# Chunk preparation of an RWKV-7 layer: decay sums during the value projections, key norms spread by TensorE, diagonal grams ahead of the gates, corner products among projections

## The diff under test

Five things. (1) The scan of the decay sums and the exponentials of them move ahead, between the value projections. (2) The key norms (8 heads x 512 tokens) no longer go through DRAM to be copied to the 64 partitions of each head; TensorE multiplies them by a 0/1 matrix, four products per layer. (3) The diagonal grams stand ahead of the first gate projection `pg0`, and so does the bonus; VectorE drains the second half of the grams, ScalarE the first. (4) The corner products stand between the `tg` projections, and no longer among the grams of the chunks. (5) SyncE's queue loads up to the chunk asked for by `rg3` before it sends the inverses to DRAM (it was up to `tg1`).

```diff
@@ jobs
+            if c == 0:
+                job("kss", "kss_sqrt", 1)
+            if c == 2:
+                for i in range(CW):
+                    job(f"nb{i}", "kk_scaled", 1 + i)
...
+        for x, ready in ((0, "corner_ready"), (1, "corner_kept")):
+            for e in range(2):
+                job(f"dg{x}{e}", ready, 1)
+        for i in range(CW):
+            job(f"bs{i}", "bonus_ready", 1 + i)
         for c in range(CW):
             job(f"pg{c}", "pg_ready", 1 + c)
...
@@ layer_sync
-            load_chunks(0, FIRST["pu"] + 1)
-            after("kk_unit", 2)
-            inc(sp.dma_start(norm_dram, key_norm), "kn_stored", 16)
-            after("kn_stored", 16)
-            for e in range(2):
-                inc(sp.dma_start(X1[RW_D * e:RW_D * e + RW_D, :, :],
-                                 norm_dram.rearrange("(c e) t -> e c t", e=2)[e].unsqueeze(0).broadcast_to([RW_D, CW, T])), "kn_spread", 16)
-            load_chunks(FIRST["pu"] + 1, FIRST["pg"] + 1)
+            load_chunks(0, FIRST["pg"])
             for n in range(0, NT, 2):
-                if n > 0:
-                    load_chunks(FIRST["pg"] + 1, FIRST["pg"] + 2)
-                after("dg_ready", n // 2 + 1)
+                after("dg_ready" if n == 0 else "dg_kept", 1)
...
-            load_chunks(FIRST["pg"] + 2, FIRST["tg"] + 2)
+            load_chunks(FIRST["pg"], FIRST["tg"])
@@ layer_tensor
-            project("v")
+            feature_job("v0", FIRST["v"])
...   (kss)
+            feature_job("v1", FIRST["v"] + 1)
+            feature_job("v2", FIRST["v"] + 2)
+            after("kk_unit", 3)
+            for c in range(CW):
+                o = open_bank(f"nb{c}")
+                full(nc.tensor.matmul(o, of_head[:, c * P:c * P + P], key_norm, start=True, stop=True))
+            feature_job("v3", FIRST["v"] + 3)
             project("pu")
-            feature_job("pg0", FIRST["pg"])
...   (dg)
-            feature_job("pg1", FIRST["pg"] + 1)
...   (bs)
+            feature_job("pg0", FIRST["pg"])
+            feature_job("pg1", FIRST["pg"] + 1)
             feature_job("pg2", FIRST["pg"] + 2)
...
             project("rg")
-            project("tg")
+            feature_job("tg0", FIRST["tg"])
+            feature_job("tg1", FIRST["tg"] + 1)
+            after("inv_spread")
+            after("corner_ready")
+            after("corner_kept")
+            corner_products("zp", lambda at, i: zt[at, i, SUB:STEP], lambda at, i: tt[at, i, :], 1)
+            feature_job("tg2", FIRST["tg"] + 2)
+            corner_products("zc", lambda at, i: tt[at, i, :], lambda at, i: zt[at, i, SUB:STEP], 0)
+            feature_job("tg3", FIRST["tg"] + 3)
@@ layer_scalar
+                    if (name, c) == ("v", 0):
+                        inc(nc.scalar.activation(key_norm, bank("kss")[0:RW_H, :], ACT.Sqrt), "kss_sqrt")
+                    if (name, c) == ("v", 2):
...
+                        after("g_sum")
+                        nc.scalar.activation(e_end[:, :, :], X2[:, :, STEP - 1:T:STEP], ACT.Exp, scale=DECAY)
+                        inc(nc.scalar.activation(X1[:, :, :], X2[:, :, :], ACT.Exp, scale=-DECAY, bias=con("off", 1)), "exp_minus")
+                    if (name, c) == ("v", 3):
+                        after("g_prev")
+                        inc(nc.scalar.activation(G_[:, :, :], G_[:, :, :], ACT.Exp, scale=DECAY, bias=con("off", 0)), "exp_prev")
...   (exp_plus after the copy of pu0; the old places of these go)
+            diag, corner = dg_views([bank(f"dg0{e}") for e in range(2)], 0)
+            for dst, src in diag:
+                ins = nc.scalar.activation(dst, src, ACT.Copy)
+            inc(ins, "dg_ready")
+            for dst, src in corner:
+                ins = nc.scalar.activation(dst, src, ACT.Copy)
+            inc(ins, "corner_ready")
             gate_out(0)
...   (the twelve dg_out evictions of both halves go; dg_views gives, per bank, the 8 diagonal and 4 corner views of one half)
@@ layer_vector
             inc(v.tensor_tensor(X1[:, :, :], KK[:, :, :], KK[:, :, :], ALU.mult), "kk_ready")
+            after("g_ready")
+            (the scan)
+            after("bank_full", FULL[f"a{CW - 1}"])
+            inc(v.tensor_copy(of_head.rearrange("p (h f) -> p h f", f=RW_D), ident[0:RW_H, 0:RW_H].unsqueeze(2).broadcast_to([RW_H, RW_H, RW_D])), "kk_unit")
+            (reciprocal and minimum of the key norm, then g_prev, then mix of v0, v1, v2, then K_ * X3)
+            for c in range(CW):
+                inc(v.tensor_tensor(KK[:, c, :], bank(f"nb{c}"), KK[:, c, :], ALU.mult), "kk_scaled")
+            (A_ * KK, A_ * X1, mix of v3, KK * -G_, r_k * R_ * K_, K_ * X1, R_ * X2)
+            diag, corner = dg_views([bank(f"dg1{e}") for e in range(2)], 1)
+            for dst, src in diag:
+                ins = v.tensor_copy(dst, src)
+            inc(ins, "dg_kept")
+            for dst, src in corner:
+                ins = v.tensor_copy(dst, src)
+            inc(ins, "corner_kept")
```

More of the change, by code:

```diff
@@ L216, in program @@
         x_keep = dram("x_keep", (P, KD * T))
-        norm_dram = dram("norm_dram", (RW_H, T))
         dg_dram = dram("dg_dram", (SUBS, NT, RW_H, SUB, SUB))
@@ L285, in program @@
         ada_sb = [a.rearrange("p k t -> p (k t)") for a in (rg_gate, ret_gate)]
-        key_norm = u_sb[0:RW_H, :]
+        key_norm, of_head = u_sb[0:RW_H, :], w_sb[0:RW_H, :]
         rq_raw, rk_raw, rv_tok = X1, V_, KK
@@ L322, in program @@
             job(f"v{c}", "mixed", 10 + c)
-        job("kss", "kss_sqrt", 1)
+            if c == 0:
[3 more added lines that the diff above has]
+                    job(f"nb{i}", "kk_scaled", 1 + i)
         for c in range(CW):
@@ L330, in corner_jobs @@
                     job(f"{name}{x}{e}", ready, 1 + 2 * x + e)
+        for x, ready in ((0, "corner_ready"), (1, "corner_kept")):
[3 more added lines that the diff above has]
+            job(f"bs{i}", "bonus_ready", 1 + i)
         for c in range(CW):
             job(f"pg{c}", "pg_ready", 1 + c)
-            if c == 0:
-                for x in range(NT // 2):
-                    for e in range(2):
[L337 to L340, removed]
             if c == 2:
@@ L351, in program @@
             job(f"tg{c}", "retg_ready", 1 + c)
+            if c == 1:
+                corner_jobs("zp", "p_ready")
+            if c == 2:
+                corner_jobs("zc", "z_ready")
         def gram_job(m, e):
@@ L358, in program @@
             job(f"py{c}", "pool_done", 1 + c)
-        for m in range(GRAMS_FIRST - 1):
+        for m in range(GRAMS_FIRST):
             for e in range(2):
                 gram_job(m, e)
[L362 to L365, removed]
         for m in range(STEPS):
@@ L460, in program @@
                           ("g_ready", 4), ("a_ready", 4), ("kk_ready", 2), ("ka_ready", 4), ("kss_sqrt", 1),
-                          ("k_mod", 1), ("rk_ready", 1), ("kk_unit", 4), ("kn_stored", 16), ("kn_spread", 32), ("bonus_ready", 4),
+                          ("k_mod", 1), ("rk_ready", 1), ("kk_unit", 4), ("kk_scaled", 4), ("bonus_ready", 4),
                           ("pu_ready", 4), ("pg_ready", 4), ("pool_step", 2 + 4 + 10 + 4 * 3), ("pool_d", 4),
@@ L464, in program @@
                           ("exp_minus", 1), ("ar_ready", 2), ("bk_ready", 2), ("tok_ready", 5 * NT),
-                          ("x_kept", 16), ("x_back", 16), ("dg_ready", 2), ("corner_ready", 2), ("dg_stored", 8 * NT * SUBS), ("dg_gathered", 16),
+                          ("x_kept", 16), ("x_back", 16), ("dg_ready", 1), ("dg_kept", 1), ("corner_ready", 1), ("corner_kept", 1), ("dg_stored", 8 * NT * SUBS), ("dg_gathered", 16),
                           ("inv_step", 2 * SUB - 1), ("inv_ready", 2), ("inv_stored", 32), ("inv_spread", 16 * (SUBS + 2)), ("z_clear", 1),
@@ L638, in setup_vector, with dg_views @@
             v.scalar_tensor_tensor(mods[:, 24:32], mods[:, 16:24], 1.0, glob("norm_first"), ALU.add, ALU.mult).then_inc(SEM["first_mods"], 1)
+        def dg_views(o, x):
+            part = slice(2 * RW_H * x, 2 * RW_H * (x + 1))
+            by_pair = lambda a: a.rearrange("p (i e) j -> p e i j", e=2)
+            of = lambda e, rows, cols: o[e][rows, :].rearrange("p (i t) -> p i t", t=STEP)[:, :, cols]
+            diag, corner = [], []
+            for k in range(SUBS):
+                rows = slice(k * SUB, k * SUB + SUB)
+                for e in range(2):
+                    diag.append((by_pair(tt[rows, part, :])[:, e], of(e, rows, slice(k % 2 * SUB, k % 2 * SUB + SUB))))
+            for p in range(2):
+                rows = slice(side_of[1 - p].start, side_of[1 - p].start + SUB)
+                for e in range(2):
+                    corner.append((by_pair(zt[rows, part, SUB:STEP])[:, e], of(e, rows, slice(SUB, STEP))))
+            return diag, corner
         def layer_sync(sp, L):
@@ L692, in load_ada @@
                     f"adaload{j % 2}", 16)
-            load_chunks(FIRST["tg"] + 2, FIRST["merge"] + 6)
```

(48 more changed lines are left out.)

## What the kernel has to compute

```python
def rwkv7_time_mix(p, shift_mu, w0, w2, a0, a2, k_k, k_a, r_k, ln_w, ln_b):
    ...
    w = -jax.nn.softplus(-(w0 + jnp.tanh(wl) @ w2)) - 0.5
    decay = jnp.exp(-jnp.exp(w.astype(jnp.float32)))
    a = jax.nn.sigmoid(a0 + al @ a2)
    ...
    kk = heads(k * k_k)
    kk = kk / jnp.maximum(jnp.sqrt(jnp.sum(kk * kk, axis=-1, keepdims=True)), 1e-12)
    k = k * (1.0 + (a - 1.0) * k_a)
    ...
    def step(S, inp):
        r_t, w_t, k_t, v_t, a_t, b_t = inp          # a_t = -kk, b_t = kk * a
        sa = jnp.einsum('bhvk,bhk->bhv', S, a_t)
        S = (S * w_t[:, :, None, :] + sa[..., None] * b_t[:, :, None, :]
             + v_t[..., None] * k_t[:, :, None, :])
        return S, jnp.einsum('bhvk,bhk->bhv', S, r_t)
    ...
    bonus = jnp.sum(r_h * k_h * r_k, axis=-1, keepdims=True) * v_h
```

## Baseline

| what | before |
|---|---|
| median of 3 runs | 1822.23 us |
| the profiled execution, its own time | 1819.75 us |
| its span | 1818.0 us |
| TensorE busy | 1692.6 us (93%) |
| VectorE busy | 1047.8 us (58%) |
| ScalarE busy | 799.1 us (44%) |
| GpSimd busy | 642.8 us (35%) |
| mean granted TensorE clock | 0.967 of full speed |

### Profiler output for the unedited kernel

One profiled execution on the slowest core, in us unless ns is written; L12 is line 12 of the kernel. 1 busy time (PEld: TensorE's weight loads), 2 busy tenths in 40 slices (PEclk: granted clock), 3 DMA queues, 4 the chain that ended last, 5 costly groups with the idle time before them and its releaser, 6 DMA issues. The chain is left out here.

```text
span 1818.0 us, 27211 instructions
## 1 busy us (share of the span) xinstructions
PE 1692.6 (93%) x11264; PEld 1343.7 (74%) x11264; DVE 1047.8 (58%) x1367; ACT 799.1 (44%) x1198; POOL 642.8 (35%) x352
## 2 busy tenths in 40 slices
PE   8998999999999899798999999989999999988883
PEld 6876777888888787687888888868888886544441
DVE  5247945566755415775647677443126627866675
ACT  3355433332223334633233222343347736866673
POOL 1348513424444333951333444434421021222210
PEclk8999999999999899999999999989999999999997
DMA  8224231225444333232223544333420066999994
GB/s 347 82 93 115 73 89 59 81 71 207 172 164 151 116 103 115 73 109 51 72 69 128 193 163 163 140 117 133 145 81 1 2 265 258 386 392 395 391 393 178
DMA packets 82610, 288.04 MB, mean 158 GB/s; under 512 B 30473, under 2 KB 30601, under 8 KB 65332
## 3 DMA queue, kind: packets, MB, share of 16 engines
q1 hardware_dynamic: 76708, 275.87, 42.1%
q0 software_dynamic: 5040, 8.25, 1.4%
q10 hardware_dynamic: 736, 2.14, 0.3%
HBM read 274.50 MB, written 22.61 MB: 163 GB/s over the span
## 5 line engine op out<-in xcount | busy, mean ns | idle before, releaser
L1585 POOL TENSOR_TENSOR wmem_r<-wmem,wmem_r 128x1024 fp32r<-128x1024 f32 x170 | 431.3, 2538 | 687.4 <-ACT wmem_r L1087 592.5
L744 PE MATMUL banks<-h_hi_r,wmem_r 128*128 128x512 f32 x1632 | 510.0, 391 | 5.7 <-POOL wmem_r L1585 3.6
L744 PEld LDWEIGHTS banks<-h_hi_r,wmem_r 128*128 128x128 f32 x1632 | 306.7, 188 | 73.6 <-issue 5.4
L1087 ACT ACTIVATE wmem_r<-wmem 128x1024 fp32r<-128x1024 f32 x170 | 180.2, 1061 | 408.9 <-DMA wmem<-wstream 405.6
L744 PE MATMUL banks<-hT_r,wmem_r 128*128 128x512 f32 x816 | 317.9, 390 | 0.0
L744 PEld LDWEIGHTS banks<-hT_r,wmem_r 128*128 128x128 f32 x816 | 153.4, 188 | 32.2 <-issue 0.8
L2793 DVE TENSOR_TENSOR slots_r<-slots,wmem_r 128x1024 fp32r<-128x1024 f32 x102 | 121.9, 1218 | 56.3 <-ACT wmem_r L2486 47.8
L2874 POOL TENSOR_TENSOR wmem_r<-wmem,wmem_r 128x1024 fp32r<-128x1024 f32 x30 | 74.7, 2491 | 201.2 <-ACT wmem_r L2344 201.2
L1525 DVE SCALAR_TENSOR_TENSOR ztp<-xT,c_act,ztp 128x256 f32<-128x256 f32 x168 | 124.9, 743 | 6.0
L1038 PE MATMUL banks<-slots_r,wmem_r 128*128 128x512 f32 x512 | 127.7, 389 | 0.0
L764 PE MATMUL banks<-wmem_r,h_hi_r 128*128 128x512 f32 x384 | 118.9, 391 | 0.0
(11 more groups left out here) (454 smaller groups left out, 3000.2 us busy)
## 6 DMA issues: line engine op xcount, KB each, us to landing
wmem<-wstream SPq DMA_DIRECT2D x206, 512.0 KB, 3.3
slots<-experts SPq DMA_DIRECT2D x80, 1024.0 KB
xT<-ada SPq DMA_DIRECT2D x24, 1024.0 KB, 5.5
xT<-experts SPq DMA_DIRECT2D x16, 1024.0 KB
slots<-ada SPq DMA_DIRECT2D x8, 1024.0 KB, 18.0
x_keep<-xT SPq DMA_DIRECT2D x2, 2048.0 KB
xT<-x_keep SPq DMA_DIRECT2D x2, 2048.0 KB
dil_rows<-dil_once SPq DMA_DIRECT2D x1, 2560.0 KB
```

Source lines behind the costliest of these rows:

```text
L744: mm = nc.tensor.matmul(o, r(lhs[:, k, :]), r(rhs[:, k, :]), start=(k == 0 and i == 0), stop=(k == KD - 1 and i == 2))
L1087: inc(nc.scalar.activation(r(chunk(b)[0]), w, ACT.Copy), "w_high")
L1585: inc(g.tensor_tensor(r(lo), lo, r(hi), ALU.subtract), "w_split")
```

## On the chip

The kernel needs nearly the same time, 0.40% more.

The changed kernel takes 1830.21 us (median of 15 runs, 1824.82 to 1833.67) against 1822.74 us of the kernel before measured beside it. The ratio is 1.0040, 95% interval 1.0029 to 1.0050: slower by some 7.5 us, where 9 us faster was forecast.

A forecast was written before the change was run, and what follows sets the result against it. TensorE, busy 93% of the span, was taken as the bound. Gains of 20.4 us, less 7.2 for norm products and 4.0 for the gate projection's bank, gave 9.2 us net, so 1813 us, range 1804 to 1821.

The forecast's parts named there:

- within 0.5%: Whole kernel: outcome class of a time within 0.5% of the kernel before; chance 0.42, against 0.48 faster and 0.10 slower.
- The grams' wait goes whole, 14.4 us: Diagonal grams: TensorE's two waits for VectorE, 14.4 us, vanish because the decay scan ends some 20 us earlier.
- The waits for weights behind the norm's trip go, 3.6 us: A projection's two waits for weights, queued behind the key norm's DRAM trip, vanish with that trip: 3.6 us gained.
- The norm products cost what the bonus products cost, 7.2 us: Four new norm-spreading products per layer, priced like the bonus's four of equal width (3.59 us): 7.2 us for both layers.
- 2 us per layer at the first gate projection's bank: First gate projection waits for a bank ScalarE must drain: 2 us left over per layer, 4 us in all.
- The corner products' stops go, a gain of 2.4 us: Between the two corner passes: with other projections placed there, TensorE's stops of 2.4 us in all go.
- a way to slower: Evictions keep 0.59 us and inverses arrive some 6 us late per layer, ending at 1828 us; slower had chance 0.10.

## Looking back

### Why the prediction was wrong

The forecast was 1813 us, in a range of 1804 to 1821; the kernel took 1830.2, 17 us more. A change of 0.4% lies in the class "within 0.5%", to which the forecast gave 0.42, but it lies outside the range and on the other side. The main cause: the change adds three losses, of 5 to 8 us each over both layers, that together outweigh what the early decay sums gave. Undone alone they brought 1825.3 us (norm products contracted over 128 rows, most of them zeros), 1823.2 us (ScalarE's evictions ahead of the weights it waits for) and 1821.9 us (corner products and the order of SyncE's queue as before). Undone together they brought 1811.6 us, 0.9939 of the kernel before (0.9925 to 0.9954). 1830.2 - 1811.6 = 18.6 us is what the three cost; 1822.8 - 1811.6 = 11.2 us is what the rest of the change is worth. The largest of the three is the step at the corner products, where 2.4 us were to be gained and 8.3 us were lost.

- **The grams' wait goes whole, 14.4 us: right.** It is gone; the scan starts at 102.5 instead of 133.5 us. The gain was even a little larger: in the grams behind the 7.2 us of idleness the clock had been at 0.58 in the mean, and in the first layer they went from 3.34 to 2.09 us.
- **The waits for weights behind the norm's trip go, 3.6 us: mostly.** They became 1.4 us.
- **The norm products cost what the bonus products cost, 7.2 us: right for the products, but the clock behind them was left out.** They took 3.84 and 3.63 us to the start of the next projection. The prediction took the price of products over 128 rows for products over 8, and did not ask what the clock would do: it fell to 0.50 for 3 us behind them, with TensorE busy all the time. Over 128 rows it stayed at 1.00, and from the first product to the grams TensorE took 30.73 and 30.74 us in place of 32.60 and 32.67, which is 3.8 us over both layers; the whole kernel gained 5 us, with a part from the clock at another place. The Trainium skill, page "TensorE: Matmul & The Clock Gate", section "What's actually happening", says that the gate follows how busy the array has recently been. This trace agrees for the two levels, 0.50 and 1.00 of 2.4 GHz; but the busy share of the profile does not tell the two cases apart, since TensorE was busy without a gap in both.
- **2 us per layer at the first gate projection's bank: right in mechanism, too small.** The waits were 2.7 and 2.5 us. The rows that the prediction names give 0.3 us for evictions of half the 0.59 us and 3.9 us for the whole, and 2 us was set between them. The evictions were as short as hoped, 0.32 us each (2.58 us for eight, 1.29 for four), yet the grams, now faster, and the bonus covered only some 5.7 us and not 6.9, and the half clock behind the wait was left out, some 1.5 us in each layer. With ScalarE's evictions ahead of the weights the kernel took 7 us less, where 4 us had been put against it.
- **The corner products' stops go, a gain of 2.4 us: the step that failed.** They went, but 6.9 us of waiting for the inverses came, with slow clock behind, and with the corner products and the queue's order put back the kernel took 8.3 us less. The prediction named late inverses only as a way to slower, with 6 us per layer, and gave them no term in the sum. Measured, the inverses' way is too long for the new place: from the end of VectorE's inversion to the start of the corner products 15.1 us passed in the first layer and 15.0 in the second, and TensorE was there 4.0 and 2.9 us sooner. The queue could not have brought them much earlier, since they left 0.6 and 1.6 us after that end. What the prediction did not see at all is the price on the other side, although the diff shows it: SyncE's queue issues in its program's order, and the change lets the inverses' trip start before the loads asked for by the last projections. With the trip first and the corner products back at their old place the last `tg` projection waited 3.4 us for its weights and nothing was gained (1830.7 us); with the loads first again the wait was gone (1821.9 us).

The sum had 20.4 us of gains against 11.2 us of costs, a net 9.2. That the kernel with the three losses undone, at 1811.6 us, comes near the forecast of 1813 does not bear the forecast out: the corner products' new place and the queue's new order are not in it. Two things stay open. How much of each loss is wait and how much clock is separated only in the stretches read above. And with 128 rows the clock stayed whole behind the first gate projection's wait as well, for which no run shows a reason.

### What to carry to other kernels

When work is moved ahead on a queue that also carries weights, follow what it pushes back: a wait that is cured at one place may only have become the next load's. Before a consumer is moved ahead, add up the whole way of what it needs, here 15 us from VectorE through DRAM, and give it a term in the sum. Put an engine's drains ahead of an operation that waits for a DMA, if another engine needs the bank. And where TensorE is the bound, price a small product by the clock in the stretch behind it as well as by its own duration.

### What the runs showed of the hardware

- The granted clock fell to 0.50 from 123 to 126 us without any idleness, behind four fp32 products of 512 columns over 8 rows; the same products over 128 rows (120 of them zeros) left it at 1.00. Over all traces it fell behind the 8 rows in nine of ten layers, behind the 128 rows in none of four.
- With the clock at 1.00 throughout, the four products over 8 rows and the five projections behind them took 31.07 us, over 128 rows 30.73: the rows by themselves cost little, the clock behind them 1.5 to 1.6 us.
- A wait of 2.7 us was followed by 2.8 us at 0.50 in the changed kernel; in the run with 128 rows the same wait of 2.66 us was followed by 1.00. So a wait of that length does not by itself decide the clock behind it.
- The inverses' trip through DRAM held SyncE's queue from 218.21 to 229.56 us, 11.4 us, in the run with the corner products alone put back; the next load of weights was issued behind it.
